# A two-layer hybrid decoder trunk: rope table loads are issued ahead of the convolution's layout transfers, and two DVE results are written packed and read with a stride

## The chip, the cores and the metric

One Trainium2 chip with 8 cores. Each core computes one of the 8 sequences of the batch with the same program; no core exchanges data with another. The metric is the device time in microseconds (us) of the slowest core. The engines are named as the profile names them: PE (TensorE), DVE (VectorE), ACT (ScalarE), POOL (GpSimd), and SP (SyncE), which here only issues DMA transfers.

## What is computed

Two layers (`DEPTH` 2) on x of shape 8 x 2048 x 1024. Each layer is

```
h = rms_norm(x); z = h @ w_in                      # 2560 columns, split over 4 groups
out_a = block-sparse attention, rotary             # 4 heads of 64, in two pairs c = 0, 1
out_b = spatial gating of chunks of 128
y = a * sigmoid(g)                                 # group c, GLU, 256 channels
y = causal_dwconv(y, width 31) + b
out_c = silu(layer_norm(y)) @ pw_w + pw_b          # pointwise
out_d = differential attention, rotary             # 4 heads, in two pairs c = 0, 1
x = x + rms_norm(concat(out_a..out_d) @ w_out)
x = x + rms_norm(gated convolutional FFN)          # width 2816
x = x + sigmoid(rms_norm(x) @ w_g) * (p @ w_p)
```

The rotary tables (cosine and sine of the positions) differ between group a (head width 64) and group d (width 32).

## The kernel before

Activations lie transposed: channels on the 128 partitions, the 2048 positions along the free dimension, worked on in `NT` = 4 tiles of 512. Every engine walks the same written order of tokens (`BODY`), and a semaphore ties each token's parts on different engines together. An engine is strictly in order: a token that waits holds back all that stand behind it on that engine.

A layer's mixer has a first stretch (projections of group a, pair 0; the spatial gating; eight steps `("cga", cc, t)` of the GLU, two channel halves by four tiles) and then attention in four phases `PHASES = [("a", 0), ("d", 0), ("a", 1), ("d", 1)]`. Each attention phase has fill work spread over its steps: during ("a", 0) the projections of ("d", 0); during ("d", 0) those of ("a", 1), and after them the convolution's 24 pieces `dc`; during ("a", 1) those of ("d", 1). In the last two phases the layer norm and the pointwise product follow. After the mixer come the dense steps (output projection, FFN, gate).

A rotation of a projected tile needs two DVE instructions, L1482 (cosine, reads `zb` that ACT copied out) and L1488 (sine, reads the product of PE's permutation), and a sum on POOL. Both read the one SBUF tile `rope`, 128 x 2 x 2048 bf16 (1 MB). It holds the table of one phase at a time, so `sp_rope` (L1986) loads it anew for each phase: the load waits (L1983) until L1488 of the last "q" tile of the phase before has run. The first phase of layer 0 uses the table where it is computed; the tables are stored once to `rope_s` in DRAM. `qk2` is the semaphore of L1488.

The GLU step: PE computes cg and ca (16 matmuls, L848), ACT takes tanh of the first into the fp32 tile `sg` (L1267), and DVE combines it with the second out of PSUM into `catT` (L1642). Within each tile of 512 positions `catT` holds them in the order (a, m), a = position modulo 4, m = position divided by 4, since the convolution wants its input as 4 phases. `sp_phases` (waits at L2029, issues at L2034) spreads it: 16 DMAs of 32 KB for each channel half move each phase to its own 32 partitions of `yph`. PE convolves out of `yph` with diagonal matrices (L992), one group g of 32 channels after the other; DVE copies the result of g to one of two staging tiles `stmp` (L1668), and `sp_conv_out` (waits at L2037, issues at L2041) moves it back by 4 DMAs to `catT`, in the order (r, m). The staging tile of g is that of g - 2, so L1668 of g waits until the 4 DMAs of g - 2 have landed. The layer norm and the pointwise product run on the permuted order; DVE's copy of the pointwise result (L1701) restores the natural one.

All of these DMAs are issued by SP in the order of the program `sp_mixer`, and SP too is strictly in order. Weight loads (`ws`) and the conversion of the FFN weights to bf16 in DRAM (`wup_s`, `wdn_s`, `wgt_s`) are issued by POOL on another queue during the attention phases.

Of the kernel before, what the change touches and what calls it, by code (L numbers as in the profile page):

```python
# [11 lines left out]
ALU = mybir.AluOpType  # L12
# [8 lines left out]
NT = 4  # L21
# [152 lines left out]
def build(known=None):  # L174
# [32 lines left out]
    with es:  # L207
        def sig(name):
            s = Sig(es.enter_context(nc.semaphore(name)), None if known is None else known[name])
            sigs[name] = s  # L210
            return s

        def tile_(stack, name, cols, dt=F32):
            return stack.enter_context(nc.sbuf_tensor(name, [128, cols], dt))[:, :]
# [14 lines left out]
        def PVv(name, n):  # L229
            return pv[:, PV_OFF[name]:PV_OFF[name] + n]  # L230

        vd = PVv("vd", L * 5 * 8).rearrange("p (l v c) -> p l v c", l=L, v=5)
        vg = PVv("vg", L * 7 * 2).rearrange("p (l v c) -> p l v c", l=L, v=7)
# [14 lines left out]
        catT = tile_(mix, "catT", 8 * SEQ, BF16).rearrange("p (c s) -> p c s", c=8)  # L248
        rope = tile_(mix, "rope", 2 * SEQ, BF16).rearrange("p (k s) -> p k s", k=2)
        sg = tile_(mix, "sg", 1024).rearrange("p (c s) -> p c s", c=2)  # L250
# [105 lines left out]
        PS = Psum(psb, psp)  # L356
# [37 lines left out]
        dia, glu, cyc, cst, lz, pwc = [sig(n) for n in ("dve_diag", "dve_glu", "dve_conv", "dve_cstat", "dve_lz", "dve_pw")]  # L394
# [15 lines left out]
        def sl(t):  # L410
            return slice(t * TW, (t + 1) * TW)
# [7 lines left out]
        PHASES = [("a", 0), ("d", 0), ("a", 1), ("d", 1)]  # L419
# [293 lines left out]
        def x_gone(e, l, t):  # L713

            e.wait_ge(*st_x[t].at(l - 1, 7))
            e.wait_ge(*hout.at(("n", l, t), 7))
# [600 lines left out]
        def x_added(l, grp, t, c):  # L1317

            return xad_v.at(l, grp, t, c) if grp == "o" and t < NT - 1 and c % 2 == 1 else xad_p.at(l, grp, t, c)
# [287 lines left out]
        def dve_token(e, l, tok):  # L1607
            kind, a = tok[0], tok[1:]
# [28 lines left out]
            if kind == "cga":  # L1637
                cc, t = a
                e.wait_ge(*tnh.at(l, cc, t))
                e.wait_ge(*gproj.at("ca", l, cc, t))  # L1640
                out = catT[:, 4 + cc, sl(t)].rearrange("p (a m) -> p m a", a=4)
                e.scalar_tensor_tensor(out=out, in0=sg[:, (cc * NT + t) % 2, :].rearrange("p (m a) -> p m a", a=4), scalar=1.0, in1=PS.of("ca", l, cc, t).rearrange("p (m a) -> p m a", a=4), op0=ALU.add, op1=ALU.mult).then_inc(*glu.tick(l, cc, t))  # L1642
            if kind == "wsb":
                e.wait_ge(*ld_g.at(l))
                if l > 0:
# [5 lines left out]
            if kind == "mm":  # L1651
                t, cc = a
# [16 lines left out]
            if kind == "l0":  # L1669
                t = a[0]  # L1670
# [7 lines left out]
            if kind == "l1":  # L1678
                t = a[0]
# [5 lines left out]
            if kind == "l2":  # L1685
                t = a[0]
# [5 lines left out]
            if kind == "l3":  # L1692
                t = a[0]
# [3 lines left out]
            if kind in ("pw", "pw2"):  # L1697
                t, co = a[0], 0 if kind == "pw" else 1
                e.wait_ge(*pwm.at(l, t, co))
                out = catT[:, 4 + co, sl(t)].rearrange("p (m r) -> p r m", r=4)  # L1700
                e.tensor_scalar(out=out, in0=PS.of("pw", l, t, co).rearrange("p (r m) -> p r m", r=4), scalar1=vg[:, l, 3, co:co + 1], scalar2=None, op0=ALU.add).then_inc(*pwc.tick(l, t, co))  # L1701
            if kind == "no":
                dve_norm_out(e, l, *a)

# [38 lines left out]
        def dve_dense(e, l):  # L1743
            for n, (kind, t, i) in enumerate(STEPS[:-2]):
                if kind == "O":
                    dve_ycopy(e, l, "o", t, 2 * i + 1)
                if kind == "U":
                    dve_taps(e, l, t, i)
                if kind == "D":
                    dve_ycopy(e, l, "f", t, i)  # L1750
                if kind == "G":
                    dve_gate(e, l, t, i)
                dve_norm_pieces(e, l, n)
                for tok in TAIL.get(n, []):
                    dve_token(e, l, tok)

        def vector_program(e):
            e.memset(lt[:, 7:8], math.pi / 2).then_inc(*rtab.tick("half"))
            e.wait_ge(*ld_pos.at())
            e.wait_ge(*ld_f.at())  # L1760
            dve_tables(e, 0)
            dve_tables(e, 1)
            e.wait_ge(*ld_p.at())
            e.wait_ge(*ld_c.at("c"))
            for l in range(L):
                for tok in BODY:
                    dve_token(e, l, tok)
                dve_dense(e, l)
# [209 lines left out]
        def sp_rope(e, l, g, c):  # L1978

            order = [(g2, c2) for g2, c2 in PHASES]  # L1980
            n = order.index((g, c))
            if n > 0:
                e.wait_ge(*qk2.at(l, *order[n - 1], "q", NT - 1))  # L1983
            else:
                e.wait_ge(*x_added(l - 1, "f", NT - 1, 7))
            e.dma_start(out=rope.rearrange("p k s -> p (k s)"), in_=rope_s[0 if g == "a" else 1]).then_inc(*ld_rope.tick16(l, g, c))  # L1986

        def sp_mixer(e, l):
            if l == 0:
                e.wait_ge(*tabs.at(0, "C"))  # L1990
                e.dma_start(out=rope_s[0], in_=rope.rearrange("p k s -> p (k s)")).then_inc(*st_rope[0].tick16())
                e.wait_ge(*rtab.at(1, 0))
            else:
                x_gone(e, l, 2)
            e.dma_start(out=glnb, in_=glnb_d[l]).then_inc(*ld_g.tick16(l, 0))
            e.dma_start(out=gb, in_=gb_d[l].rearrange("c p s -> p c s")).then_inc(*ld_g.tick16(l, 1))
            e.dma_start(out=wsf, in_=wsT_d[l].rearrange("h j i -> j h i")).then_inc(*ld_g.tick16(l))
            if l == 0:
                e.wait_ge(*tabs.at(1, "C"))
                e.dma_start(out=rope_s[1], in_=ropeD.rearrange("p k s -> p (k s)")).then_inc(*st_rope[1].tick16())  # L2000
                e.wait_ge(*st_rope[0].at())
                e.wait_ge(*st_rope[1].at())
            for cc in range(2):
                sp_phases(e, l, cc)
            sp_rope(e, l, *PHASES[1])
            sp_rope(e, l, *PHASES[2])
            for g in range(8):
                sp_conv_out(e, l, g)
            sp_rope(e, l, *PHASES[3])
            e.wait_ge(*pvm.at(l, *ATT[LAST_OF["a", 1]]))  # L2010
            sp_x(e, l, 0)
            e.wait_ge(*precast.at(l, "g", 3))
            sp_up(e, l, 0)
            sp_up(e, l, 2)
            e.wait_ge(*dconv.at(l, 7))
            sp_x(e, l, 1)
            e.wait_ge(*pvm.at(l, *ATT[-1]))
            sp_x(e, l, 2)
            sp_up(e, l, 1)
            e.wait_ge(*nout.at(l, "d1", NT - 1, 0))  # L2020
            sp_x(e, l, 3)

        def sp_phases(e, l, cc):
            if cc == 0:
                if l > 0:
                    x_gone(e, l, 1)
                else:
                    e.wait_ge(*nout.at(0, "x", NT - 1, 7))
            e.wait_ge(*glu.at(l, cc, NT - 1))  # L2029
            for g in range(4 * cc, 4 * cc + 4):  # L2030
                for a in range(4):
                    r = slice(32 * (g % 4), 32 * (g % 4) + 32)
                    src = catT[r, 4 + cc, :].rearrange("p (t a m) -> p t a m", t=NT, a=4)[:, :, a, :]
                    e.dma_start(out=yph[32 * a:32 * a + 32, g, 8:520].rearrange("p (t m) -> p t m", t=NT), in_=src).then_inc(*(ld_y[cc].tick16(l) if (g % 4, a) == (3, 3) else ld_y[cc].tick16(l, g, a)))  # L2034

        def sp_conv_out(e, l, g):
            e.wait_ge(*cyc.at(l, g))  # L2037
            for r in range(4):
                rows = slice(32 * (g % 4), 32 * (g % 4) + 32)
                dst = catT[rows, 4 + g // 4, :].rearrange("p (t r m) -> p t r m", t=NT, r=4)[:, :, r, :]  # L2040
                e.dma_start(out=dst, in_=cyo[g % 2][32 * r:32 * r + 32, :].rearrange("p (t m) -> p t m", t=NT)).then_inc(*(st_cy[g % 2].tick16(l, g) if r == 3 else st_cy[g % 2].tick16(l, g, r)))  # L2041

        def sp_x(e, l, t):
            src = x_d[t] if l == 0 else x_s[l - 1, t]
            if l > 0:
                e.wait_ge(*st_x[t].at(l - 1, 7))
            e.dma_start(out=xt[t].rearrange("p c s -> p (c s)"), in_=src).then_inc(*ld_x[t].tick16(l))
# [37 lines left out]
        def sp_up(e, l, n):  # L2085
            e.dma_start(out=wups[n % 3].rearrange("p k g n -> p (k g n)"), in_=wup_s[l, n % NJ]).then_inc(*ld_up[n % 3].tick16(l, n))
# [75 lines left out]
```

## Time and profile before

| | us |
|---|---|
| median of 3 runs | 2376.93 (2370.8, 2376.93, 2519.3) |
| the profiled execution, its own time | 2372.74 |
| its span (first to last instruction) on the slowest core, core 4 | 2370.6 |
| spans of the eight cores | 2352.1 to 2370.6 |
| PE busy | 2073.5 (87%) |
| DVE, ACT, POOL busy | 1427.0, 1423.1, 959.4 (60%, 60%, 40%) |
| chain that ended last, share of DMA | 6% |

The page gives busy times over the span of core 4; "L" numbers are lines of the kernel. A wait in the views is the idle time of an engine ahead of an instruction, with what ended it. "issue" is time in which an engine waited for nothing that the profile shows. The mixer of layer 0 lies at about 0 to 550 us of the span, that of layer 1 at about 1200 to 1715 us.

### The profile page before, as it was taken

The numbers are of one execution on the slowest core, as the hardware profiler recorded it, in microseconds if no ns is written. First come the engines' busy times: TensorE is split into PE (matmuls) and PEld (weight loads), VectorE is DVE, ScalarE is ACT, GpSimd is POOL, SyncE is SP. The second block draws the span as 40 slices with busy tenths as digits, with TensorE's granted clock in tenths as the row PEclk, the third lists the DMA queues.
The fourth block names the chain that finished last, engine by engine and source line by source line (L and its number), as shares of the span: only waits on it lengthen the run. The fifth ranks groups of instructions, "written<-read, shape, count | busy, mean of one in ns | idle before, by whom it ended". The sixth has DMA issues, their size and how long they took to land.

```text
span 2370.6 us, 39637 instructions; the slowest of 8 cores (2352.1 to 2370.6 us)
## 1 busy us (share of the span) xinstructions
PE 2073.5 (87%) x10785; PEld 962.8 (41%) x10992; DVE 1427.0 (60%) x2013; ACT 1423.1 (60%) x2238; POOL 959.4 (40%) x978
## 2 busy tenths in 40 slices
PE   5868878769999999999989688787799999999998
PEld 2434434324444444444445344342344443444443
DVE  5755634663785847666577655347448768374746
ACT  5736767886674636454454577668866555373623
POOL 4432412442771716252615432134256554161713
PEclk9989989989999999999999899998899999999999
DMA  8335363632145454443552334445223544544426
GB/s 218 79 69 81 60 86 72 114 89 80 64 159 164 133 168 145 143 146 115 142 155 50 75 72 79 83 72 105 70 81 123 182 138 138 175 138 150 136 91 191
DMA packets 87247, 274.37 MB, mean 116 GB/s; under 512 B 26784, under 2 KB 28704, under 8 KB 83392
## 3 DMA queue, kind: packets, MB, share of 16 engines
q1 hardware_dynamic: 73888, 214.45, 28.0%
q0 software_dynamic: 13152, 57.38, 15.8%
q8 instruction: 103, 1.69, 0.3%
q14 instruction: 104, 0.85, 0.1%
HBM read 306.09 MB, written 57.67 MB: 153 GB/s over the span
## 4 chain that ended last, share of the span: by engine, by line
PE 54%; issue 12%; DVE 9%; ACT 9%; POOL 8%; DMA 6%; SPq 1%; DVEq 0%; ACTq 0%; POOLq 0%; another core or an unknown queue 0%
PE psp L1116 13%; PE psp L1126 12%; PE psp L926 5%; PE psp L945 5%; PE psp L1105 4%; PE psp L863 4%; POOL yt L1896 3%; POOL fT L1909 3%; ACT P L1209 3%; PE psp L885 2%; DMA catT<-stmp 2%; DMA rope<-rope_s 2%; DVE tap L1731 2%; PE psp L848 2%; PE psp L1137 2%
## 5 line engine op out<-in xcount | busy, mean ns | idle before, releaser
L1116 PE MATMUL psp<-hT_sb,wups 128*128 128x512 bf16 x2760 | 627.6, 380 | 22.8 <-DVE tap L1733 14.4
L1209 ACT ACTIVATE P<-psp 128x1024 bf16<-128x1024 f32 x480 | 414.1, 891 | 119.8 <-PE psp L928 59.8
L1116 PEld LDWEIGHTS psp<-hT_sb,wups 128*128 128x128 bf16 x2816 | 271.1, 98 | 363.7 <-issue 50.2
L1126 PE MATMUL psp<-fT,wdns 128*128 128x512 bf16 x1378 | 312.4, 379 | 6.5 <-POOL fT L1909 3.4
L1731 DVE SCALAR_TENSOR_TENSOR tap<-psp,pv_sb,tap 128x511 f32<-128x511 f32 x352 | 262.5, 746 | 79.8 <-ACT tap L1424 68.0
L1424 ACT ACTIVATE tap<-psp,pv_sb 128x512 f32<-128x512 f32 x352 | 268.9, 775 | 35.9 <-PE psp L1116 33.5
L1733 DVE SCALAR_TENSOR_TENSOR tap<-psp,pv_sb,tap 128x510 f32<-128x510 f32 x352 | 263.4, 748 | 37.3 <-DVE tap L1731 0.9
L926 PE MATMUL psp<-Qm,Kd 128*128 128x512 bf16 (+3 forms) x616 | 183.7, 367 | 76.3 <-ACT P L1209 71.7
L1909 POOL TENSOR_TENSOR fT<-tap 128x512 bf16<-128x512 f32 x176 | 226.0, 1286 | 53.9 <-ACT tap L1429 51.3
L1350 ACT ACTIVATE sq<-psp 128x512 bf16<-128x512 f32 x128 | 76.3, 596 | 285.0 <-PE psp L1126 241.0
L1723 DVE TENSOR_SCALAR yt<-psp,pv_sb 128x512 f32<-128x512 f32 x96 | 71.9, 749 | 272.3 <-ACT sq L1350 272.3
L1896 POOL TENSOR_TENSOR yt<-yt,rsY 128x512 f32<-128x512 f32 x128 | 170.2, 1335 | 118.2 <-ACT rsY L1355 118.2
L1126 PEld LDWEIGHTS psp<-fT,wdns 128*128 128x128 bf16 x1408 | 137.2, 98 | 173.5 <-issue 10.3
L1929 POOL TENSOR_TENSOR tap<-tap,corr 128x4 f32<-128x4 f32 x132 | 35.1, 266 | 422.5 <-DVE tap L1733 422.5
L945 PE MATMUL psp<-P,vD 128*128 128x512 bf16 (+3 forms) x634 | 180.3, 374 | 19.4 <-DVE ocp L1557 17.6
L863 PE MATMUL psp<-hT_sb,ws 128*128 128x512 bf16 x494 | 127.6, 392 | 40.6 <-DVE t L1488 16.4
L1901 POOL TENSOR_TENSOR x<-x,yt 128x512 f32<-128x512 f32 x104 | 139.6, 1342 | 17.9 <-POOL yt L1896 8.8
L1429 ACT ACTIVATE tap<-tap 128x512 f32<-128x512 f32 x176 | 110.4, 629 | 52.5 <-POOL tap L1929 52.2
L1137 PE MATMUL psp<-hT_sb,wgs 128*128 128x512 bf16 x500 | 121.4, 383 | 15.8 <-DMA wgs<-wgt_s 5.5
L1717 DVE SCALAR_TENSOR_TENSOR hT_sb<-x,pv_sb,rsX 128x512 bf16<-128x512 f32 x160 | 132.7, 864 | 2.3 <-ACT rsX L1355 2.3
L1482 DVE TENSOR_TENSOR t<-zb,rope 128x512 f32<-128x512 bf16 x64 | 51.6, 809 | 129.5 <-ACT zb L1189 82.2
L926 PEld LDWEIGHTS psp<-Qm,Kd 128*128 128x128 bf16 x640 | 58.6, 101 | 167.8 <-issue 142.2
(188 smaller groups left out, 3066.9 us busy)
## 6 DMA issues: line engine op xcount, KB each, us to landing
wups<-wup_s SPq DMA_DIRECT2D x176, 512.0 KB, 3.6
wdns<-wdn_s SPq DMA_DIRECT2D x64, 704.0 KB, 4.1
wup_s<-w_up POOLq DMA_DIRECT2D x44, 512.0 KB, 8.0
wgs<-wgt_s SPq DMA_DIRECT2D x32, 512.0 KB, 4.7
wdn_s<-w_down POOLq DMA_DIRECT2D x16, 704.0 KB, 8.4
ws<-w_in POOLq DMA_DIRECT2D x40, 256.0 KB, 5.8
xst<-xT SPq DMA_DIRECT2D x16, 512.0 KB, 12.6
x<-xT SPq DMA_DIRECT2D x4, 2048.0 KB, 9.5
```

What stands on the lines that cost most here:

```text
L863: i = e.matmul(PS.of("proj", *key), lhsT=W(g, c, kind)[:, kc, :], rhs=hT[:, kc, sl(t)], start=kc == 0, stop=kc == 7)
L926: i = e.matmul(pair[:, m, c0:512], lhsT=keys[:, kt * 128:(kt + 1) * 128], rhs=q[:, c0:512], start=True, stop=jd < 0)
L945: i = e.matmul(PS.of("O", l, *unit, m)[:, c0:512], lhsT=v_and_ones(g, kt, m if g == "a" else hh), rhs=p_slot(st)[:, m, c0:512], start=kt = ...
L1116: i = e.matmul(pair[:, gi, :], lhsT=wups[n % 3][:, kc, gi, :], rhs=hT[:, kc, sl(t)], start=kc == 0, stop=kc == 7)
L1126: i = e.matmul(bank, lhsT=wdns[n % 2][:, j, :], rhs=fT[:, j, :], start=j == 0, stop=j == NJ - 1)
L1137: i = e.matmul(pair[:, 0, :], lhsT=wgs[n % 2][:, kc, dd * 128:(dd + 1) * 128], rhs=hT[:, kc, sl(t)], start=kc == 0, stop=kc == 7)
L1209: e.activation(out=p_slot(st)[:, :, c0:512], in_=PS.of("s", l, *st)[:, :, c0:512], func=AF.Exp, scale=0.125 if st[0] == "a" else DSCALE).t ...
L1424: e.activation(out=tap[TAP_AT[key]][:, gi, :], in_=ps, func=AF.Identity, scale=fcw[:, l, jj, 2:3], bias=fcb[:, l, jj:jj + 1]).then_inc(*ut ...
L1731: e.scalar_tensor_tensor(out=tp[:, gi, 1:512], in0=ps[:, 0:511], scalar=fcw[:, l, jj, 1:2], in1=tp[:, gi, 1:512], op0=ALU.mult, op1=ALU.ad ...
L1733: e.scalar_tensor_tensor(out=tp[:, gi, 2:512], in0=ps[:, 0:510], scalar=fcw[:, l, jj, 0:1], in1=tp[:, gi, 2:512], op0=ALU.mult, op1=ALU.ad ...
L1896: e.tensor_tensor(out=yc, in0=yc, in1=rsY, op=ALU.mult).then_inc(*ymul.tick(l, grp, t, c))
L1909: e.tensor_tensor(out=fT[:, j, :], in0=tp[:, 0, :], in1=tp[:, 1, :], op=ALU.mult).then_inc(*fmul.tick(l, t, j))
```

## The change

Three things, in both layers alike.

1. In `sp_mixer` the load of the table for ("d", 0), `sp_rope(e, l, *PHASES[1])`, is issued before the 32 layout DMAs `sp_phases` instead of behind them.
2. The load of the table for ("d", 1), `sp_rope(e, l, *PHASES[3])`, is issued before the 8 groups of `sp_conv_out` instead of behind them. The load for ("a", 1) keeps its place between the two.
3. The GLU result (L1642) and the pointwise result (L1701) have the loops of their access patterns swapped: before, the sources were read packed and the destination written with a stride; now the destination is written packed and the sources are read with a stride. The contents of `catT` are the same.

```
-                out = catT[:, 4 + cc, sl(t)].rearrange("p (a m) -> p m a", a=4)
-                e.scalar_tensor_tensor(out=out, in0=sg[...].rearrange("p (m a) -> p m a", a=4), scalar=1.0,
-                    in1=PS.of("ca", l, cc, t).rearrange("p (m a) -> p m a", a=4), ...)
+                out = catT[:, 4 + cc, sl(t)].rearrange("p (a m) -> p a m", a=4)
+                e.scalar_tensor_tensor(out=out, in0=sg[...].rearrange("p (m a) -> p a m", a=4), scalar=1.0,
+                    in1=PS.of("ca", l, cc, t).rearrange("p (m a) -> p a m", a=4), ...)
...
-                out = catT[:, 4 + co, sl(t)].rearrange("p (m r) -> p r m", r=4)
-                e.tensor_scalar(out=out, in0=PS.of("pw", l, t, co).rearrange("p (r m) -> p r m", r=4), ...)
+                out = catT[:, 4 + co, sl(t)].rearrange("p (m r) -> p m r", r=4)
+                e.tensor_scalar(out=out, in0=PS.of("pw", l, t, co).rearrange("p (r m) -> p m r", r=4), ...)
...
+            sp_rope(e, l, *PHASES[1])
             for cc in range(2):
                 sp_phases(e, l, cc)
-            sp_rope(e, l, *PHASES[1])
             sp_rope(e, l, *PHASES[2])
+            sp_rope(e, l, *PHASES[3])
             for g in range(8):
                 sp_conv_out(e, l, g)
-            sp_rope(e, l, *PHASES[3])
```

## Rows read from the trace of the kernel before

**Rows 1.** The page: chain that ended last, share by line.

```profile
PE psp L1116 13%; PE psp L1126 12%; PE psp L926 5%; PE psp L945 5%; PE psp L1105 4%; PE psp L863 4%; POOL yt L1896 3%; POOL fT L1909 3%; ACT P L1209 3%; PE psp L885 2%; DMA catT<-stmp 2%; DMA rope<-rope_s 2%; DVE tap L1731 2%; PE psp L848 2%; PE psp L1137 2%
```

**Rows 2.** Waits of the whole span: us in total, times, longest.

```profile
DVE t L1482 <- DMA rope<-rope_s: 46.1, 4, 15.4
...
DVE stmp L1668 <- DMA catT<-stmp: 32.9, 3, 16.1
```

**Rows 3.** Timeline of SP's issues, layer 0: start, length, what.

```profile
91.82 0.34 SPq L2000 DMA_DIRECT2D rope_s<-ropeD  x1
118.43 28.35 SPq L2034 DMA_DIRECT2D yph<-catT  x32
```

**Rows 4.** The chain that ended last, 98 to 245 us: table loads.

```profile
146.90 10.59 DMA rope<-rope_s
...
216.47 15.40 DMA rope<-rope_s
```

**Rows 5.** Timeline of DVE, layer 0: start, length, [idle before <- ender].

```profile
86.47 0.68 DVE L1488 TENSOR_TENSOR t<-psp,rope 128x512 f32<-128x512 f32 x1
...
124.50 4.54 DVE L1508 TENSOR_REDUCE kmf<-Kaug 64x8 f32<-64x2048 bf16 x2
...
130.21 2.42 DVE L1642 SCALAR_TENSOR_TENSOR catT<-sg,psp 128x512 bf16<-128x512 f32 x1
...
133.07 2.41 DVE L1642 SCALAR_TENSOR_TENSOR catT<-sg,psp 128x512 bf16<-128x512 f32 x1
...
157.64 0.69 DVE L1482 TENSOR_TENSOR t<-zb,rope 128x512 f32<-128x512 bf16 x1 [15.42 <-DMA rope<-rope_s]
```

**Rows 6.** Timeline of PE, layer 0, around the same stretch.

```profile
109.22 5.30 PE L848 MATMUL psp<-hT_sb,ws 128*128 128x512 bf16 x16 [1.84 <-DVE catT L1642]
...
126.51 3.63 PE L848 MATMUL psp<-hT_sb,ws 128*128 128x512 bf16 x16
...
136.46 0.58 PE L926 MATMUL psp<-Qa,Kaug 128*128 128x512 bf16 x1 [5.15 <-DVE lnd L1658]
...
160.59 0.35 PE L897 MATMUL psp<-kmb,Qa 128*128 128x8 bf16 x8 [10.29 <-DVE t L1488]
```

**Rows 7.** Windows: busy PE PEld DVE ACT POOL, PE clock, DMA share, GB/s.

```profile
150.00:161.00 11.00, 0.71 (x11) 0.39 (x11) 3.08 (x5) 1.38 (x2) 0.65 (x1) 0.67 0.31 102
161.00:175.00 14.00, 11.67 (x73) 5.46 (x72) 8.95 (x22) 7.22 (x11) 7.80 (x8) 0.89 0.06 5
```

**Rows 8.** Timeline of PE, layer 1: first score and stall.

```profile
1307.82 0.59 PE L926 MATMUL psp<-Qa,Kaug 128*128 128x512 bf16 x1 [1.79 <-DVE catT L1642]
...
1331.87 0.35 PE L897 MATMUL psp<-kmb,Qa 128*128 128x8 bf16 x8 [9.56 <-DVE t L1488]
```

**Rows 9.** DVE groups by form: count, busy us, mean ns.

```profile
L1739 DVE SCALAR_TENSOR_TENSOR tap<-tap,psp 128x512 f32<-128x512 f32 x64 | 43.8, 685 | 47.9 <-ACT tap L1404 47.8
...
L1642 DVE SCALAR_TENSOR_TENSOR catT<-sg,psp 128x512 bf16<-128x512 f32 x16 | 38.8, 2426 | 3.6 <-ACT sg L1267 3.5
...
L1701 DVE TENSOR_SCALAR catT<-psp,pv_sb 128x512 bf16<-128x512 f32 x16 | 20.6, 1360 | 16.2 <-PE psp L1020 16.2
```

**Rows 10.** The chain, 290 to 1330 us: store, table load.

```profile
299.60 12.26 DMA catT<-stmp
...
1323.84 4.88 DMA rope<-rope_s
```

**Rows 11.** Timeline of DVE, both layers, convolution stretch.

```profile
294.02 0.68 DVE L1488 TENSOR_TENSOR t<-psp,rope 128x512 f32<-128x512 f32 x1
...
311.96 0.75 DVE L1668 TENSOR_SCALAR stmp<-psp,pv_sb 128x512 bf16<-128x512 f32 x1 [2.30 <-DMA catT<-stmp]
...
368.19 0.69 DVE L1482 TENSOR_TENSOR t<-zb,rope 128x512 f32<-128x512 bf16 x1 [2.47 <-ACT zb L1189]
...
1477.09 0.75 DVE L1668 TENSOR_SCALAR stmp<-psp,pv_sb 128x512 bf16<-128x512 f32 x1 [0.67 <-PE psp L992]
```

**Rows 12.** Timeline of PE at that store wait, layer 0.

```profile
313.18 1.79 PE L992 MATMUL psp<-yph,diag 128*128 128x512 bf16 x6 [3.03 <-DVE stmp L1668]
```

More of the change, by code:

```diff
@@ L1640, in dve_token @@
                 e.wait_ge(*gproj.at("ca", l, cc, t))
-                out = catT[:, 4 + cc, sl(t)].rearrange("p (a m) -> p m a", a=4)
-                e.scalar_tensor_tensor(out=out, in0=sg[:, (cc * NT + t) % 2, :].rearrange("p (m a) -> p m a", a=4), scalar=1.0, in1=PS.of("ca", l, cc, t).rearrange("p (m a) -> p m a", a=4), op0=ALU.add, op1=ALU.mult).then_inc(*glu.tick(l, cc, t))
+                out = catT[:, 4 + cc, sl(t)].rearrange("p (a m) -> p a m", a=4)
+                e.scalar_tensor_tensor(out=out, in0=sg[:, (cc * NT + t) % 2, :].rearrange("p (m a) -> p a m", a=4), scalar=1.0, in1=PS.of("ca", l, cc, t).rearrange("p (m a) -> p a m", a=4), op0=ALU.add, op1=ALU.mult).then_inc(*glu.tick(l, cc, t))
             if kind == "wsb":
@@ L1699, in dve_token @@
                 e.wait_ge(*pwm.at(l, t, co))
-                out = catT[:, 4 + co, sl(t)].rearrange("p (m r) -> p r m", r=4)
-                e.tensor_scalar(out=out, in0=PS.of("pw", l, t, co).rearrange("p (r m) -> p r m", r=4), scalar1=vg[:, l, 3, co:co + 1], scalar2=None, op0=ALU.add).then_inc(*pwc.tick(l, t, co))
+                out = catT[:, 4 + co, sl(t)].rearrange("p (m r) -> p m r", r=4)
+                e.tensor_scalar(out=out, in0=PS.of("pw", l, t, co).rearrange("p (r m) -> p m r", r=4), scalar1=vg[:, l, 3, co:co + 1], scalar2=None, op0=ALU.add).then_inc(*pwc.tick(l, t, co))
             if kind == "no":
```

## The prediction

> **What bounds the kernel now.** I read the page first. Its chain is mostly PE, but two shares are transfers inside the mixers: the table load `rope<-rope_s` and the convolution's way back `catT<-stmp`, 2% each, some 50 us each [rows 1]. A load of 1 MB should not be on that chain, so the waits come next: DVE stood 46.1 us in 4 waits for the table and 32.9 us in 3 waits for the stores [rows 2]. The reader should see that the edit touches both: it moves two table loads, one of them to a place ahead of those very stores.
>
> Then the timelines of layer 0, which show why the load is late. L1488 of group a's last "q" tile ran at 86.47 [rows 5], and the second table was sent to DRAM at 91.82 [rows 3]. From about 98 us on (the store to DRAM plus some 5 us, what a transfer of 1 MB alone takes [rows 10]) the load could go. But SP stood at the layout DMAs: their first half went from 118.43, the second only after the last GLU step, which began at 133.07 [rows 3, 5]. The load was issued at 146.90 and took 10.59 us [rows 4]; DVE waited 15.42 us for it, to 157.64 [rows 5]. PE had other work for a part of it and stood 10.29 us, until 160.59 [rows 6]. In 150 to 161 us PE, ACT and POOL were busy 0.71, 1.38 and 0.65 us of 11 [rows 7]: nobody gained from the pause, so all of it can come back. Layer 1 repeats it with 9.56 us of PE idle [rows 8].
>
> **The change part by part.**
>
> **First move, ("d", 0) ahead of the layout DMAs.** It adds and removes no DMA. The new wait at L1983 (for 86.47) stands ahead of everything else on SP; behind it are the 32 layout DMAs, which in layer 0 could not start before 118.43. A load from 98 us that takes 5 to 15.4 us (the shortest and longest row [rows 4, 10]) lands by 114, so neither is delayed, and the first reader, near 142 us (157.64 less 15.42), finds it landed. The layout DMAs themselves are wanted only for the convolution, whose third copy is at 311.96 [rows 11], so they keep their cover; nothing on PE or DVE is queued behind SP. The gain is the PE idle: 10.29 + 9.56 = **19.9 us**. A second term hangs on it: after the pause PE's granted clock averages 0.89 over 14 us [rows 7], so it ran part of that at the lower level; 0.11 x 14 = 1.5 us a layer, **3.0 us** in all, with 0 as the other end. If a weight load of POOL's queue came late in place of the table, as much as half of the 19.9 would stay (a rival below).
>
> The load for ("a", 1) keeps its trigger, the last L1488 of ("d", 0). Its 15.40 us load at 216.47 [rows 4] and DVE's waits for it stay: of the 4 waits [rows 2] two go, one in each layer, and two remain.
>
> **Second move, ("d", 1) ahead of the convolution's stores.** What it can win: the first reader in the third phase, at 368.19, waited 2.47 us for ACT and not for the table [rows 11]. So it wins **0**. What it can cost: its trigger, L1488 of the last "q" of ("a", 1), falls at 294.02, just ahead of the first store, so SP's wait costs nothing, but 1 MB now stands in SP's queue directly before the first 4 stores. DVE's third copy (L1668) needs the first group's stores: already now it waited 2.30 us, to 311.96 [rows 11], the last store having taken 12.26 us [rows 10], and PE behind it 3.03 us [rows 12]. All attention work of DVE is queued behind that copy. A load alone takes 4.88 us (layer 1's) [rows 10], and beside other transfers 10.59 to 15.40 [rows 4]. The transfers that crowd the first store are there today too, and they only have to be done once; what is added is 1 MB of work, so I take the row of the load alone, 4.9 us, for layer 0, where the path runs through this wait already. In layer 1 the same copy, at 1477.09, waited for PE, 0.67 us [rows 11], so the stores had landed with a little to spare; I take 3. Cost **8 us**, ends 0 and 2 x 15.4 less that slack, some 29.
>
> **The swapped loops.** The GLU instruction takes 2.43 us with a strided bf16 destination, 16 of them; the same kind of instruction, fp32 from SBUF and from PSUM, takes 0.685 us where all is packed (L1739) [rows 9]. No row shows a DVE read with a stride. The nearest strided row is the pointwise copy with a stride of 4 elements, 1.36 us; the new reads have exactly this stride of 4 elements. I take 1.36 for the GLU, ends 0.69 and 2.43 and, since two sources carry a stride now where one destination did, something above: a saving of **1.07 us** each, between 1.74 and below 0.
>
> Where it counts: PE waited for the first GLU's bank until 109.22 (1.84 us) [rows 6], so PE's row of matmul blocks starts 1.07 earlier and ends at 129.1 instead of 130.14 (126.51 + 3.63 [rows 6]). DVE then was behind it: the sixth GLU, two reductions from 124.50, the seventh GLU at 130.21 and the eighth at 133.07 [rows 5] kept PE from its first score until 136.46 (5.15 us idle) [rows 6]. New: the sixth GLU starts 1.07 earlier, the reductions 2.14 earlier, at 122.4; the seventh GLU 5.71 later, at 128.1; the eighth 2.86 - 1.07 = 1.79 later, at 129.9, just behind PE's end; the first score 3.39 - 1.07 = 2.32 later, at 132.2. That is 4.3 us. In layer 1 the first score waited only for the seventh GLU (L1642, to 1307.82) [rows 8], three terms of 1.07: 3.2 us. Together **7.5 us**, ends 12.2 (at 0.69) and 0.
>
> The rule that speaks against this edit first as the row shows it: a stride on the destination costs (2426 - 685) / 512 = 3.4 ns an element [rows 9]. The Trainium skill, "Vector Engine (DVE) Microarchitecture Reference", section 5.2, says that a stream of 4-byte words keeps its rate only in runs of two or more adjacent words, on whichever port, and gives 2.5 ns per column for both sources stepping by a small stride. By it, as an estimate, the GLU would come to some 1.36 us; no row here shows that.
>
> The pointwise copy (1.36 us, 16 times) is read out of PSUM with a stride of 128 elements now. Anything from 0.69 to 2.43 is possible; PE and POOL are waited for around it (16.2 us idle ahead of it [rows 9]), so I cost it at 0.
>
> **Sum.** 19.9 + 3.0 + 7.5 - 8 = 22.4 us. Against the profiled execution's own 2372.74 us (span 2370.6 and 2.1 around it): 2350.3. The median of the three runs, 2376.93, lies 4 us above that execution; I keep the profiled one. Forecast **2350 us**.
>
> **The rivals.**
>
> *The load crowds the stores.* The ("d", 1) load in front of the stores takes what a load beside POOL's weight conversion took, 10.59 to 15.40 us [rows 4], and the whole of it goes to DVE's third copy. Then the cost is 19 to 29 us in place of 8: 2361 to 2371. For it: the first store already needed 12.26 us [rows 10]. Against it: the crowd is finite work. Chance 0.17. The Trainium skill, "DMA: Bandwidth & Descriptors", section "Queues, rings and completion order", has each DMA engine take turns between queues packet by packet and work one ring in order, by which the stores would stand behind all of the table and each of its packets take turns with POOL's.
>
> *The load is hidden.* It is done before the first store matters, cost 0: 2342. Chance 0.2.
>
> *Another wait takes the table's place.* With the table there, the projections of ("d", 0) stand for their weights, or DVE for POOL's sums, and half of the 19.9 stays: 2360. Against it: in the pause nothing but the table is waited for. Chance 0.08.
>
> *The strided reads are dearer than the strided write (slower than before).* Place: DVE between 106 and 136 us and its twin. If each of the two strided sources cost what the strided destination does, the GLU would take 0.69 + 2 x 1.74 = 4.17 us, 1.74 more than now, on 15 GLUs ahead of the first scores (8 and 7): 26 us lost, against 19.9 + 3.0 - 8 = 14.9 won: 2384. It decides from 2.43 + 14.9 / 15 = 3.4 us a GLU. Chance 0.03.
>
> *The change doesn't do what it says.* SP doesn't get to the load earlier, since the trigger is late: then only 7.5 - 8 remains, 2373. 86.47 against 118.43 speaks against it [rows 3, 5]. Chance 0.02.
>
> **How the numbers follow.** The forecast has the remaining 0.5. Its own bounds are 2372.7 - 19.9 - 3.0 - 12.2 = 2337.6 below (GLU at 0.69, no cost of the load) and 2372.7 - 19.9 + 15 = 2368 above (no gain from clock and GLU, half of the dearest collision). That takes in all rivals but the last two and the upper end of the first: range 2337 to 2368. 2% of the median is 47.5 us, about what a measurement of this kernel can tell from no change; no case reaches 2329 or 2424, only things outside of these cases. Faster by over 2%: 0.04, within 2%: 0.94, slower: 0.02.
>
> **What would show it.** Right, if in the changed profile SP's table load starts near 98 us and DVE has 2 waits for the table in place of 4; PE has no idle of 10 us between the first score and 175 us; L1642 lies near 1.36 us; the first score comes some 4 us earlier; and DVE's third copy of layer 0 waits some 7 us for the stores, PE 8. Wrong, if L1642 stays at 2.4 or above, if a new wait for a weight load stands where the table's was, or if the stores of the convolution cost over 10 us a layer more.

## The result and the profile after

The changed kernel took 2340.11 us (median of 9 runs, 2331.3 to 2492.5) beside 2375.84 us (10 runs) for the one before: a ratio of 0.9855, 95% interval 0.983 to 0.9879, some 34 us less. In a later comparison it came out at 0.9852 (0.9832 to 0.9873). The forecast was 2350 us, 22 us less: the direction was right and the time lies in the range, but the gain is half as large again. The profiled execution took 2338.17 us, its slowest core 2336.6. In some executions of any of these kernels the cores of one die have a lower granted clock and take longer (here those of 2446.36 and 2492.5 us); ratios and profiles are those of the others.

The page of the changed kernel, as [rows 1]: the shares of the chain that ended last. The table load `rope<-rope_s` is no longer among the fifteen largest; the stores `catT<-stmp` still are.

```profile
PE psp L1116 13%; PE psp L1126 12%; PE psp L926 6%; PE psp L945 5%; PE psp L1105 4%; PE psp L863 4%; POOL yt L1896 4%; ACT P L1209 3%; PE psp L848 3%; POOL fT L1909 3%; DMA catT<-stmp 2%; PE psp L1137 2%; PE psp L885 2%; DVE tap L1731 2%; PE psp L956 1%
```

Its waits, as [rows 2] (total, times, longest):

```profile
DVE stmp L1668 <- DMA catT<-stmp: 33.9, 4, 15.4
...
DVE t L1482 <- DMA rope<-rope_s: 14.9, 2, 9.7
```

Two of the four waits for the table are gone, with 31.2 of their 46.1 us. The two left are for ("a", 1), whose load was not moved.

SP's issues in layer 0, as [rows 3]: the load starts at 97.15 and the layout DMAs follow when the GLU lets them.

```profile
91.33 0.34 SPq L2000 DMA_DIRECT2D rope_s<-ropeD  x1
97.15 0.34 SPq L1986 DMA_DIRECT2D rope<-rope_s  x1
113.27 26.23 SPq L2034 DMA_DIRECT2D yph<-catT  x32
197.82 77.98 SPq L1986 DMA_DIRECT2D rope<-rope_s  x2
276.13 67.89 SPq L2041 DMA_DIRECT2D catT<-stmp  x32
```

PE in layer 0 and then in layer 1, as [rows 6] and [rows 8]: a projection block, the first score, and the gating group (L897) at which the pause ended before.

```profile
107.38 3.61 PE L848 MATMUL psp<-hT_sb,ws 128*128 128x512 bf16 x16 [0.52 <-DVE catT L1642]
...
129.36 0.38 PE L926 MATMUL psp<-Qa,Kaug 128*128 128x512 bf16 x1 [2.41 <-DVE lnd L1658]
...
143.39 0.34 PE L897 MATMUL psp<-kmb,Qa 128*128 128x8 bf16 x8
...
1289.84 0.38 PE L926 MATMUL psp<-Qa,Kaug 128*128 128x512 bf16 x1 [0.23 <-issue]
...
1303.24 0.34 PE L897 MATMUL psp<-kmb,Qa 128*128 128x8 bf16 x8
```

From first score to gating group 24.13 us (136.46 to 160.59) have become 14.03, and the waits of 10.29 and 9.56 us are gone. The two stretches of [rows 7], both taken 8 us earlier, roughly what the first score gains, same columns:

```profile
142.00:153.00 11.00, 8.70 (x52) 3.96 (x52) 7.50 (x20) 7.58 (x11) 4.80 (x5) 1.00 0.03 5
153.00:167.00 14.00, 11.80 (x132) 8.04 (x131) 10.47 (x13) 9.71 (x16) 8.32 (x8) 1.00 0.35 59
```

PE is busy 8.70 us where it was 0.71, and the granted clock is 1.00 (2.4 GHz throughout) where it averaged 0.89.

DVE's two edited instructions, as [rows 9]:

```profile
L1642 DVE SCALAR_TENSOR_TENSOR catT<-sg,psp 128x512 bf16<-128x512 f32 x16 | 17.2, 1073 | 7.8 <-PE psp L848 4.2 <-ACT sg L1267 3.5
...
L1701 DVE TENSOR_SCALAR catT<-psp,pv_sb 128x512 bf16<-128x512 f32 x16 | 11.9, 747 | 18.1 <-PE psp L1020 18.1
```

The GLU instruction went from 2426 to 1073 ns, the pointwise copy from 1360 to 747.

**Where the time came from.** To place the gain, the start of the same work is read in the timelines of all eight cores; the table gives the mean over the cores, in us, by which each kernel is ahead of the one before. Each is one execution, and ends of single executions differ by some 10 us from core to core, so differences between neighbouring columns say more than the last one. S is the first score, G the gating group, F the issue of the first convolution store, L the end of the issue of the last, M the start of layer 1's mixer; 0 and 1 are the layers.

```
                        S0    G0    F0    L0     M    S1    G1    F1    L1   end
before, at           137.2 160.2 293.6 354.7 1223.3 1302.3 1326.5 1456.1 1512.4 2361.1
changed                7.7  16.8  18.1  16.3  16.7  22.0  32.8  33.9  32.3  33.6
changed, again         6.1  15.3  16.9  15.9  14.7  19.6  30.4  30.9  28.3  27.5
e1_loops_only          6.3   6.5   7.3   7.6   6.3  12.0  12.8  12.9  12.4  11.9
e2_first_move          0.8   9.7  11.2  10.4   9.2   9.6  18.4  19.4  17.5  16.3
e3_second_move        -0.3  -0.1  -0.7  -1.6  -2.2  -2.4  -2.8  -3.8  -4.5  -5.9
e4_without_second      6.4  15.6  16.7  15.2  13.2  18.3  29.1  30.5  29.5  28.6
e4b_without_second     6.6  15.7  17.6  16.2  13.7  19.4  30.2  31.5  30.6  29.5
e10_pointwise_only    -0.2   0.5   0.4   1.0   0.1  -0.3  -0.6  -1.4  -2.8  -2.4
e5_split_load          6.3  15.5  23.5  20.9  18.6  23.9  34.7  39.4  34.0  32.6
e7_paced_conversion    5.8  15.0  16.4  22.4  24.0  29.1  39.8  40.9  42.9  45.7
e8_split_and_paced     6.5  15.7  23.7  30.4  29.8  35.0  45.8  50.5  51.9  52.8
e9_best_without_second 6.4  15.6  23.6  29.6  28.2  33.5  44.3  48.9  51.5  50.0
```

In the changed kernel the loops bring 7.7 us by the first score of layer 0 and 22.0 - 16.7 = 5.3 in layer 1; from score to gating group the first move brings 9.1 and 10.8; up to the first store another 1.3 and 1.1 follow; over the stores 1.8 and 1.6 go back.

### The profile page after: what moved, and what is told of

It is laid out like the page before. It is cut to its first block, busy times and chain, and to the rows that moved or that the text cites. A ratio compares the mean times of both kernels' runs of the same rounds, so it can differ in the third digit from the quotient of the medians.

```text
span 2336.6 us, 39844 instructions; the slowest of 8 cores (2316.5 to 2336.6 us)
## 1 busy us (share of the span) xinstructions
PE 2083.8 (89%) x10992; PEld 962.8 (41%) x10992; DVE 1404.9 (60%) x2013; ACT 1421.5 (61%) x2238; POOL 961.7 (41%) x978
## 4 chain that ended last, share of the span: by engine, by line
PE 57%; issue 11%; ACT 9%; POOL 8%; DVE 8%; DMA 6%; SPq 1%; ACTq 0%; DVEq 0%; POOLq 0%
PE psp L1116 13%; PE psp L1126 12%; PE psp L926 6%; PE psp L945 5%; PE psp L1105 4%; PE psp L863 4%; POOL yt L1896 4%; ACT P L1209 3%; PE psp L848 3%; POOL fT L1909 3%; DMA catT<-stmp 2%; PE psp L1137 2%; PE psp L885 2%; DVE tap L1731 2%; PE psp L956 1%
## 5 line engine op out<-in xcount | busy, mean ns | idle before, releaser
L926 PE MATMUL psp<-Qm,Kd 128*128 128x512 bf16 (+3 forms) x640 | 189.5, 368 | 75.8 <-ACT P L1209 72.2
L1137 PE MATMUL psp<-hT_sb,wgs 128*128 128x512 bf16 x512 | 123.8, 384 | 16.1 <-DMA wgs<-wgt_s 6.2
L1423 ACT ACTIVATE halo<-psp 128x2 f32<-128x2 f32 x264 | 45.4, 172 | 116.8 <-PE psp L1116 108.2
```

The lines of the kernel that those rows point to most:

```text
L926: i = e.matmul(pair[:, m, c0:512], lhsT=keys[:, kt * 128:(kt + 1) * 128], rhs=q[:, c0:512], start=True, stop=jd < 0)
L1137: i = e.matmul(pair[:, 0, :], lhsT=wgs[n % 2][:, kc, dd * 128:(dd + 1) * 128], rhs=hT[:, kc, sl(t)], start=kc == 0, stop=kc == 7)
```

## The experiments

### Each part alone

The edits are those of the change: **e1** has the swapped loops with SP's order of before; **e2** only the first move; **e3** only the second; **e4** and **e4b** (one kernel, run at two times) all but the second; **e10** only the swapped loops of the pointwise copy (L1701).

```
e2 (before ->)
+            sp_rope(e, l, *PHASES[1])
             for cc in range(2):
                 sp_phases(e, l, cc)
-            sp_rope(e, l, *PHASES[1])
e3 (before ->), and the other way round for e4 and e4b (after ->)
             sp_rope(e, l, *PHASES[2])
+            sp_rope(e, l, *PHASES[3])
             for g in range(8):
                 sp_conv_out(e, l, g)
-            sp_rope(e, l, *PHASES[3])
e10 (before ->); e1 has this and L1641 to L1642 of the change
-                out = catT[:, 4 + co, sl(t)].rearrange("p (m r) -> p r m", r=4)
+                out = catT[:, 4 + co, sl(t)].rearrange("p (m r) -> p m r", r=4)
-   ... in0=PS.of("pw", l, t, co).rearrange("p (r m) -> p r m", r=4) ...
+   ... in0=PS.of("pw", l, t, co).rearrange("p (r m) -> p m r", r=4) ...
```

> Only the swapped loops of L1642 and L1701; all table loads where they were. Theory A (each part acts on its own, at the sizes that the changed kernel's timelines suggest): the first score comes 7.7 us earlier in layer 0 and some 5 more in layer 1, nothing else moves, 13 us faster in all (0.9945 of before). Theory B (the forecast's terms): 7.5 us faster, with the changed kernel's surplus of some 11 us coming only from the parts together. Theory C: most of the whole gain is the shorter DVE instructions, the loads were hidden anyway: over 25 us. Both A and B expect the 10 us idle of PE and DVE's 4 waits for the table to be there unchanged, and L1642 at 1.07 us as in the changed kernel.

Measured: 0.9943 (0.9924 to 0.9963), some 13.5 us less. The rows of PE and the wait line of DVE:

```profile
131.94 0.38 PE L926 MATMUL psp<-Qa,Kaug 128*128 128x512 bf16 x1 [2.42 <-DVE lnd L1658]
...
155.40 0.35 PE L897 MATMUL psp<-kmb,Qa 128*128 128x8 bf16 x8 [9.67 <-DVE t L1488]
```

```profile
DVE t L1482 <- DMA rope<-rope_s: 46.6, 4, 14.7
```

The first score comes sooner and the pause behind it keeps its length: the load was queued behind the GLU, so it came sooner by as much. The loops are worth more than the 7.5 us forecast, which lies below the interval (8.8 to 18 us).

> Only the (d, 0) table load ahead of the layout DMAs; loops as before, (d, 1) load as before. Theory A and the forecast agree here: PE's idle of 10.3 and 9.6 us goes, with some 1 to 1.5 us of clock behind each, 20 to 23 us faster (0.991), first score where it was in layer 0. Theory C: under 10 us. L1642 stays at 2.43 us.

Measured: 0.9899 (0.9884 to 0.9914), some 24 us less. PE and DVE's waits:

```profile
136.98 0.59 PE L926 MATMUL psp<-Qa,Kaug 128*128 128x512 bf16 x1 [5.16 <-DVE lnd L1658]
...
150.85 0.34 PE L897 MATMUL psp<-kmb,Qa 128*128 128x8 bf16 x8
```

```profile
DVE t L1482 <- DMA rope<-rope_s: 16.8, 2, 9.7
```

The wait of 5.16 us for DVE is as before [rows 6], the pause is gone. The move is worth what was forecast, 22.9 us with its clock term (interval 20 to 28 us).

> Only the (d, 1) table load ahead of the convolution's stores. Nothing can be won by it, since the first reader waited for ACT. Forecast: 8 us slower (1.0034), DVE's third copy waits 7 us for the stores in layer 0 in place of 2.3. Theory A: 3 to 4 us slower over both store stretches, hardly to be told from 0. A rival: the load hides fully and the time is the same.

Measured: 0.9988 (0.9976 to 1.0001). The eight copies of DVE show that the wait came and what it was worth; these are the third, fourth, fifth and sixth, where before had 311.96 [rows 11], 319.31, 325.21 and 344.04:

```profile
315.72 0.75 DVE L1668 TENSOR_SCALAR stmp<-psp,pv_sb 128x512 bf16<-128x512 f32 x1 [4.79 <-DMA catT<-stmp]
324.07 0.75 DVE L1668 TENSOR_SCALAR stmp<-psp,pv_sb 128x512 bf16<-128x512 f32 x1 [5.36 <-PE psp L992]
329.98 0.75 DVE L1668 TENSOR_SCALAR stmp<-psp,pv_sb 128x512 bf16<-128x512 f32 x1 [2.62 <-PE psp L992]
345.47 0.75 DVE L1668 TENSOR_SCALAR stmp<-psp,pv_sb 128x512 bf16<-128x512 f32 x1 [12.80 <-DMA catT<-stmp]
```

Counted from the first copy (295.74 here, 294.62 before) the third is 2.6 us later, the fifth 3.7, the sixth only 0.3. Over all cores, from the first store, the third went from 15.2 to 17.7 us and the sixth from 45.2 to 46.05. The sixth ends a wait for the fourth group's stores, and that wait shrank from a mean of 15.5 to 12.05 us. In layer 1 the third copy is 1.0 us later (15.0 to 16.0) and the sixth 0.6. Beside those stores POOL issues five weight conversions at once; first before, then e3:

```profile
317.13 2.46 POOL L1832 DMA_DIRECT2D wup_s<-w_up  x5
```

```profile
319.92 2.46 POOL L1832 DMA_DIRECT2D wup_s<-w_up  x5
```

> The changed kernel with the (d, 1) load put back behind the stores: first move and loops only. Theory A: 3 to 4 us faster than the changed kernel, 37 us faster than before (0.9845). Forecast's term: 8 us faster than the changed kernel (0.982). If the second move hides something that only shows once the rest is faster: slower than the changed kernel.

> The changed kernel with the (d, 1) load back behind the stores, once more, since the first time left too few comparable runs. Since the second move alone measured 0.9988 with 1 inside the interval: the same as the changed kernel within 3 us. The forecast's term of 8 us would make it 0.982 of before.

Measured: e4 has no ratio, as its six executions run from 2342.14 to 2603.93 us (the two lowest are 2342.14 and 2343.25); e4b gave 0.9865 (0.9836 to 0.9894). Beside 0.9855 and 0.9852 for the changed kernel the second move makes no difference that shows. In the table the kernels with the first move but not the second also fall back over the stores: 0.8 and 1.9 us in e2, 1.5 and 1.0 in e4, 1.4 and 0.9 in e4b, against 1.8 and 1.6. So a cost of the second move of 1 to 2 us may be there (e3 alone loses 0.9 and 0.7), not 8; e10, which moves no load, gains 0.6 and loses 1.4 over the same stretches, so this is near what single executions can tell.

> The kernel before with the loops of L1701 alone swapped. 16 instructions get 0.6 us shorter, 10 us of DVE in all, off the path by the forecast: the same time within 2 us (0.999 to 1.001). Rival: what the loops bring beyond the first stretch comes from here, 3 us or more faster.

Measured: 0.999 (0.9974 to 1.0005). The copy took 746 ns as in the changed kernel, and no gain shows: costing it at 0 was right, and e1's gain is the GLU's.

### Which operand's stride costs

**e6** writes the GLU with another pattern in each quarter; where a pattern differs from the kernel's, `catT` gets its elements in another order, so of this run only the length of the instruction is read.

```
+ do, d0, d1 = {(0, 0): (packed, strided, packed), (0, 1): (packed, packed, strided),
+               (1, 0): (packed, packed, packed), (1, 1): (strided, packed, packed)}[l, cc]
```

> The changed kernel with the GLU's access patterns mixed, 4 tiles each, so that the output is not the reference's: layer 0, first half: only the SBUF source strided; layer 0, second half: only the PSUM source strided; layer 1, first half: nothing strided; layer 1, second half: only the destination strided, by 4 elements. What is read is the length of L1642. Theory A (each strided stream costs by itself and the larger decides): SBUF source alone 1.07 us, PSUM source alone 0.75 as the pointwise copy now shows, none 0.69 to 0.75, destination alone 1.36 as the pointwise copy showed before. Theory B (costs of both sources add): 0.88 each. If SBUF reads are free: 0.75 and 1.07 the other way about.

Measured, one row of each quarter: only the SBUF source strided, only the PSUM source, nothing, only the destination (4 elements apart, where before had 128).

```profile
107.20 1.08 DVE L1644 SCALAR_TENSOR_TENSOR catT<-sg,psp 128x512 bf16<-128x512 f32 x1 [1.77 <-ACT sg L1267]
...
120.06 0.69 DVE L1644 SCALAR_TENSOR_TENSOR catT<-sg,psp 128x512 bf16<-128x512 f32 x1 [2.51 <-PE psp L848]
...
1272.95 0.67 DVE L1644 SCALAR_TENSOR_TENSOR catT<-sg,psp 128x512 bf16<-128x512 f32 x1
...
1278.38 1.31 DVE L1644 SCALAR_TENSOR_TENSOR catT<-sg,psp 128x512 bf16<-128x512 f32 x1
```

The whole price of the new reads, 0.39 us, is that of the SBUF source; the stride on the PSUM source costs nothing here. The pointwise copy agrees: it reads PSUM with 128 elements between neighbours in 0.747 us, and L1668, the same operation with all packed, takes 0.75. The Trainium skill, "Vector Engine (DVE) Microarchitecture Reference", section 5.2, has single 4-byte words cost time under the heading of the SBUF access granule, and the SBUF source's rows agree that they do. The 1.36 us that the prediction estimated from its 2.5 ns per column lies 0.29 us above the 1.07 of both sources strided, and the measured time decides.

### What is left of the waits

**e5** cuts each table load in four, each part issued when its quarter of the old table is free:

```
+ for t in range(NT):
+     if n > 0: e.wait_ge(*qk2.at(l, *order[n - 1], "q", t))
+     e.dma_start(out=rope[:, :, sl(t)], in_=rope_s[...][:, :, sl(t)]).then_inc(*ld_rope[t]...)
```

> The changed kernel with each table load cut into four, one for each tile of 512 positions: part t is issued when the rotation of the phase before has read part t, and the first reader waits for part 0 alone. Theory A: DVE's two remaining waits (some 8 to 10 us in layer 0, 5 to 7 in layer 1) are the length of a 1 MB load and nothing else, so they fall under 3 us each, and 8 to 12 us come back (0.981 of before, the changed kernel being at 0.9855). Rival: the wait is for ACT and the projection behind it, and time moves by under 3 us.

Measured: 0.9818 (0.9795 to 0.9842), where the changed kernel had 0.9855 (0.983 to 0.9879); the intervals overlap, so the 9 us between the two ratios are likely and not certain. No wait for the table is left; DVE's first reader of the ("a", 1) table waits for ACT:

```profile
204.85 0.69 DVE L1482 TENSOR_TENSOR t<-zb,rope 128x512 f32<-128x512 bf16 x1 [1.50 <-ACT zb L1189]
```

By F0 it is 5.4 us ahead of the changed kernel, and in the stores, until M, 3.5 of that goes back. Layer 1 repeats it: 5.5 us ahead at F1, 1.7 at L1, and nothing at the end (32.6 beside 33.6). DVE's sixth copy waits 14.0 and 14.6 us for the stores (mean over the cores, layers 0 and 1), where the changed kernel has 12.2 and 11.1, so 1.8 and 3.4 us go back in that wait; why it grows was not tested.

**e7** holds six of POOL's weight conversions back: the first until DVE's second copy is done, the others until the fourth to the eighth (the numbers in the code count groups from 0):

```
+ after = {15: 1, 16: 3, 17: 4, 18: 5, 19: 6, 20: 7}.get(n)
+ if after is not None:
+     e.wait_ge(*cyc.at(l, after))
```

> The changed kernel with POOL's weight conversions in the convolution stretch paced: number 15 waits for DVE's second copy, 16 to 20 for the fourth to eighth (before, five were issued at once). Theory A (the later store wait swallowed the cost of the second move, because the store of the fourth group stood behind POOL's burst of five): DVE's waits of 11 to 15 us before the sixth copy fall under 5 us, 15 to 25 us come back over both layers (0.977 of before). Rival 1: the stores are slow by themselves (256-byte pieces), the waits stay and the time is the same. Rival 2: pacing only shifts the crowd into the next phase, gain under 5 us.

Measured: 0.9774 (0.9747 to 0.9801). The sixth copy, 49.42 us behind the first before, comes after 40.86 (278.99 to 319.85) and waits for PE:

```profile
319.85 0.75 DVE L1668 TENSOR_SCALAR stmp<-psp,pv_sb 128x512 bf16<-128x512 f32 x1 [5.31 <-PE psp L992]
```

In the table the stretch from F0 to L0 now gains 6.0 us where the changed kernel loses 1.8. With the burst taken apart the long wait for the stores is gone on all eight cores, in both layers, so it was the burst that made them late.

**e8** is e5 and e7 together; **e9** is e8 with the ("d", 1) load back behind the stores.

> Both of the above together. Theory A: they lie in different stretches and add, 25 to 35 us faster than the changed kernel (0.973 of before). Rival: PE and ACT are the limit of the attention phases once the waits are gone, and the sum is under two thirds of the two.

> The split and paced version with the (d, 1) load back behind the stores, in four parts there. Theory A (the second move's cost of some 3 us at the third copy was swallowed only by POOL's burst, which is gone here): 3 to 6 us faster than the split and paced version (0.9739), so 0.972. Rival 1: the cost was never there, the same time. Rival 2: with the stretch shorter by 30 us the load behind the stores lands too late for its first reader, and this one is slower.

Measured: e8 0.9739 (0.9715 to 0.9763), e9 0.9747 (0.973 to 0.9763). The third and the sixth copy of e8, and its head of the page:

```profile
286.23 0.75 DVE L1668 TENSOR_SCALAR stmp<-psp,pv_sb 128x512 bf16<-128x512 f32 x1 [0.67 <-PE psp L992]
...
305.86 0.75 DVE L1668 TENSOR_SCALAR stmp<-psp,pv_sb 128x512 bf16<-128x512 f32 x1 [5.30 <-PE psp L992]
```

```profile
span 2312.1 us, 39895 instructions; the slowest of 8 cores (2303.2 to 2312.1 us)
```

The two edits add up (0.0037 and 0.0081 below the changed kernel's ratio singly, 0.0116 together). e8, at 2321.97 us, is with e9 the fastest kernel of the study; by the ratios it is some 28 us (0.0116 x 2376) faster than the changed one. e9's Theory A, that without the burst the second move would show, fell: e8 and e9 are alike. In e8 the load goes in four parts, though, three of them issued 7 to 17 us before the first store, so the pair does not price the load in one piece.

e7 has it in one piece ahead of the stores. Counted from the first store, its third copy comes at 15.5 us in layer 0 and 15.0 in layer 1 (means of eight cores), where the changed kernel has 18.4 and 16.1 and the one before 15.2 and 15.0. One core, the slowest, still waited for the stores in layer 0; on six the wait is 0, on one 0.85 us:

```profile
298.92 0.75 DVE L1668 TENSOR_SCALAR stmp<-psp,pv_sb 128x512 bf16<-128x512 f32 x1 [4.74 <-DMA catT<-stmp]
```

e7 issues one conversion 8.0 us after the first store that the changed kernel issues after 3.9, and this comes before the third copy. So the load in front of the stores delayed that copy of layer 0 on all eight cores only with two conversions right beside it. e7 without the second move was not run.

## Why the forecast was right, and where it missed

**First move: right, in place and in size.** 19.9 us were forecast; in the changed kernel 9.1 + 10.8 = 19.9 come between first score and gating group (e2: 8.9 + 8.8). SP's load started at 97.15 (forecast 98) and two waits remained. The clock term of 3.0 shows as 2.4 us up to the first stores, with a granted clock of 1.00 where 0.89 stood. The term's size is in part luck: 0.89 is core 4's, and in the same 161 to 175 us the eight cores had 0.69 to 0.94. Over the 14 us behind the gating group they average 0.81 in layer 0 and 0.78 in layer 1, and all have 1.00 in both layers wherever the load was moved; the forecast's rule with these means would have given 5.7 us. No other wait took the table's place; this rival fell, as did the one in which the change doesn't do what it says.

**Swapped loops: mis-sized, 7.5 forecast, 11 to 13 measured.** The table has 7.7 + 5.3 in the changed kernel, 6.3 + 5.7 in e1 and 6.1 + 4.9 in the changed kernel again. From the first GLU to the first score, mean over the cores, layer 0 took 30.5 us before, 24.3 in e1 and 23.7 in the changed kernel; layer 1 took 26.4 before and 21.1 in both. Three things were missed. The GLU was taken as 1.36 us, by the pointwise copy, whose stride is on its bf16 destination; the new stride is on fp32 reads, and e6 shows that of those only the SBUF one costs: 1.07 us, a saving of 1.35 in place of 1.07. And in layer 1 three savings were counted where four count. DVE's GLUs followed each other there without waiting for PE; the sixth in the profile before has no idle time ahead of it:

```profile
1297.19 2.42 DVE L1642 SCALAR_TENSOR_TENSOR catT<-sg,psp 128x512 bf16<-128x512 f32 x1
```

From the first GLU (1281.41) to the reductions (1299.22) it took 17.81 us, in e1 13.84 (1274.51 to 1288.35): 3.97 us, three savings ahead of the reductions in place of two; with the seventh GLU that makes 5.3 us, as the table has it. In layer 0 the forecast's count holds four savings as well, which at 1.35 make 5.4 us; the slowest core of e1 shows 4.9 (from the first GLU, 106.94, to the first score: 25.00 us, before 29.92), that of the changed kernel 6.6 (106.06 to 129.36: 23.30). The 1.7 between these two is PE's first block: 5.30 us before [rows 6] and in e1, 3.61 in the changed kernel, where the window of 110 to 120 us has a granted clock of 1.00; before it had 0.86:

```profile
110.00:120.00 10.00, 9.95 (x52) 4.15 (x52) 10.00 (x12) 3.40 (x6) 7.07 (x11) 0.86 0.08 8
```

```profile
110.00:120.00 10.00, 10.00 (x66) 4.43 (x65) 7.90 (x12) 2.67 (x5) 8.27 (x11) 1.00 0.49 56
```

This third miss, a clock term in layer 0 that the forecast did not have, goes with the loops. Averaged over the eight cores that window has 0.80 before and in e3, 0.81 in e10 and 0.85 in e2, all with the old GLU, and 0.96 in e1, 0.99 in the changed kernel, 0.97 in its second profile and in e4b, all with the new one. As an estimate, 0.16 x 10 us = 1.6 us of clock stand between before and e1; how early the clock rises differs from core to core. The rival of strided reads dearer than the strided write (4.17 us) fell.

**Second move: the wait came as foreseen, its cost did not.** Forecast were 8 us: 4.9 on DVE's third copy in layer 0 and 3 in layer 1. On the slowest core of the changed kernel the third copy of layer 0 waited 5.79 us for the stores (forecast some 7) and PE behind it 6.51 (forecast 8). The mean over the cores is 4.1, before 0.4, so the copy came 3.2 us later in layer 0 and 1.1 in layer 1, where 4.9 and 3 were forecast:

```profile
296.15 0.75 DVE L1668 TENSOR_SCALAR stmp<-psp,pv_sb 128x512 bf16<-128x512 f32 x1 [5.79 <-DMA catT<-stmp]
...
327.54 0.75 DVE L1668 TENSOR_SCALAR stmp<-psp,pv_sb 128x512 bf16<-128x512 f32 x1 [15.42 <-DMA catT<-stmp]
```

```profile
297.37 2.72 PE L992 MATMUL psp<-yph,diag 128*128 128x512 bf16 x6 [6.51 <-DVE stmp L1668]
```

The failed step is "the path runs through this wait already". It did as far as the fifth copy; the sixth stands behind a longer wait (before, the longest of DVE's three for the stores [rows 2]), which ends when the crowded stores land and, for the most part, not when DVE comes. In e3 the fifth copy is 4.3 us later (mean, from the first store), the sixth waits 3.5 us less and is 0.8 later. That is the rival "the load is hidden" in its size, though not in its reason: the load was not done before the first store mattered. It gave 2342 us; with the loops at the table's 13.0 it would have been 2337, with 2338.17 in the profiled execution and 2340.11 as the median. That the load crowds the stores came true for the third copy and not for the time, and by e7 hardly even for the copy once a conversion beside it is held back.

**Sum.** 19.9 + 2.4 + 13.0 = 35.3 us, less 3.4 over the stores: 31.9, with 1.7 in the stretches between 33.6 at the table's end, and 34 by the ratio. This is the account of one execution; the second profile of the changed kernel ends 27.5 us ahead. e2 (2.7), e4 (2.5) and e4b (2.3) lose over the stores as well, so about 1 us of the 3.4 is the second move's; why the first move leaves its trace there was not tested. The forecast's two large misses, 4 to 5.5 us of loops and 8 us of a cost of which 1 to 2 may be there, lie on the same side, so they add: the time lies in the range, 10 us from the forecast.

## What to carry to other kernels

Issue a load when its buffer is free, not in the order of use, and look at what else in the queue waits for something later. Before a new wait is priced, look for the next longer wait on the same engine and ask what ends it: if that is another queue's work, the new wait costs little, and the larger gain lies in that queue (spreading six background transfers brought some 19 us, the one line of SP's order 24). When loops are swapped, these rows speak for packing the narrow destination and leaving the stride to the PSUM source. And read a clock over all cores before it is priced: the slowest core's was not the mean.

## What the runs showed of the hardware

- A stride of 4 elements on one operand of a 128x512 DVE instruction with fp32 sources, which takes 0.67 to 0.69 us when packed (e6, all cores): PSUM source 0.67 to 0.69 us, SBUF source 1.06 to 1.11, bf16 destination 1.28 to 1.31. With 128 elements between neighbours the bf16 destination took 2.43, while the pointwise copy reads PSUM with such a stride in 0.747, beside 0.75 for L1668 with all packed.
- Stores of the convolution that wait beside bursts of weight conversion kept DVE waiting up to 16.1 us [rows 2]; with the conversions spread over the same stretch DVE had no wait for them at its sixth copy, on any core.
- The granted clock of PE behind the 10 us pause averaged 0.81 and 0.78 over 14 us (mean of eight cores, layers 0 and 1), between the levels of 1.2 and 2.4 GHz; without the pause it was 1.00 on all cores.
